# Sample attention of a hybrid decoder step: turned keys leave PSUM through ScalarE and VectorE by turns instead of through ScalarE alone

## The chip, the cores and the metric

The kernel runs on one core of a Trainium2 chip. The metric is the device time of one execution in microseconds (us), taken as the median of several runs. The engines are PE (TensorE, matmuls and transposes), ACT (ScalarE), DVE (VectorE), POOL (GpSimd) and SP (SyncE, which here issues all the DMAs).

## The reference, cut to what matters

The reference is one inference step of a two-layer decoder trunk: 256 prompt tokens, and 8 decoding sequences ("samples") with 8 new tokens each. Every layer projects the tokens with `w_in`, mixes them in three ways (A: dilated window attention, B: an RWKV-7 recurrence, C: grouped-query window attention), applies `w_out` and then a SwiGLU feed-forward part. Everything is float32. The change touches only the attention of the samples, mixers A and C:

```
# per layer; A has 8 heads of 64 and three branches, the cache holds the last 2048 rotated keys and values
for window, dil in ((128, 1), (512, 4), (2048, 16)):
    kg, vg = k_all[:, idx], v_all[:, idx]          # cache and the 8 new rows
    s = einsum('bthd,btjhd->bthj', q, kg) * ATTN_SCALE
    lse = logsumexp(where(valid, s, -inf))
    out = einsum('bthj,btjhd->bthd', exp(s - lse), vg)
# merged over branches by softmax(lse); C: 16 query heads on 2 kv heads, window 128, with sinks
```

## The kernel before

The five engines run programs written out by hand, and semaphores order them. Each layer goes through the same stages: norm, the `w_in` matmuls, the recurrence, the attention of the prompt, the attention of the samples, `w_out`, norm, and the feed-forward matmuls. The weight matmuls take most of the time. The attention of the samples is a stage of some 140 us per layer.

In that stage the 8 samples are taken in four pairs, q = 0 to 3. The cached keys of a pair come from DRAM into `cK` as rows (key position on the partitions). A score matmul needs them with the head dimension on the partitions, so PE turns them: `turn(q, t)` writes up to four 128x128 transposes into one PSUM bank, and a copy brings that bank into one of eight SBUF tiles `ktr`. A pair has 26 turns. Turns 0 to 15 fill 512 columns each, 16 to 23 fill 256, and 24 and 25 (mixer C) fill 128. Over all pairs and both layers they have a running number g, and turn g uses bank 4 + g % 2, so even turns have bank 4 and odd turns bank 5. Four turns and their four tiles make a group for A; `score(q, group)` multiplies the queries with the four tiles into banks 0 to 3, and the seventh group does so for C with two tiles.

PE's order is given by `keys` and `values`:

- `keys(q)`: turns 0 to 3, then waits for the queries (`qbd`) and, for q > 0, for VectorE to have read the scores of the pair before (`smb`); then for each group the four turns of the next group and the scores of this one. `select(q - 2)` stands ahead of group 3's scores.
- `values(q)`: turns the exponentials and multiplies them with the cached values.
- The whole: `keys(0)`, `keys(1)`, `values(0)`, `keys(2)`, `values(1)`, `keys(3)`, `values(2)`, then the last `select` and `values(3)`.

In the kernel before, ScalarE makes every copy out of banks 4 and 5 (`key_tiles`, L758 to L767). It waits for the turn (`ktp`) and for the scores that last used the tile (`sc`), copies, and counts `ktc`. Turn g waits for `ktc` to reach g - 1 (L1534), which means that copy g - 2 has left the bank. `score` waits for its tiles' copies (L1548, L1554). In `key_tiles(1)` ScalarE makes the exponentials of pair 0 ahead of turns 4 and 8 (`exps(0, ...)`, L769 on); those of later pairs come after the copies of `values`.

VectorE in that stage does `scores(q)` (L1153: scale and mask the scores out of PSUM into SBUF, count `smb`, take the maxima, count `bnm`, on which `exps` waits), `weighted(q)` (L1169: scale the products of `values(q)`, count `om`, on which `select(q)` waits) and `outputs(q)` (L1182: copy what `select(q)` made). Its order before is `scores(0)`, then for each q `outputs(q - 1)`, `scores(q + 1)`, `weighted(q)`.

SP issues the loads: keys of a pair two ahead when `ktp` says that the tile has been turned (`next_keys`, L445), values when `pvq` says that the values before have been used (`next_values`, L451). All issues stand in one queue.

Of the kernel before, what the change touches and what calls it, by code (L numbers as in the profile page):

```python
# [37 lines left out]
P = 128  # L38
# [3 lines left out]
NB = 8  # L42
# [128 lines left out]
def build(nc, I, O, at):  # L171
    ctx = ExitStack()
    with ctx:
# [111 lines left out]
        def C(name, rows=P, cols=None):  # L285
# [7 lines left out]
            tok tokc exd G Gc et Z Zc TZ TW TA TAc NV NVc TNV U Uc Sm SP Y Yc mz mk U1 U1c ux Se SF So Soc  # L293
            gn gnc ysq gv vr sd rn gsd grn xl xs keep kf cl drr bl vx TT WZ rk2 xrs sqd ssd hlp hpp qp qp0 bz kb et0 E1 NT RB tnv rw rot rotc kv kvc qz qbd
            S sm nmx pex pn PT ptc O oc
            rope snk ktp ktc sc bS smb bnm bex pt2 ptd pvq om sel bo mix dve act fin fint finc fina out souts pool""".split()
        sem = {n: ctx.enter_context(nc.semaphore("s_" + n)) for n in names}
        segs = segments()
        block = ctx.enter_context(nc.Block())
# [14 lines left out]
        TURNS, GROUPS = 26, 7  # L314
# [275 lines left out]
        def _(act):  # L590
# [54 lines left out]
            for l in range(DEPTH):  # L645
# [110 lines left out]
                        act.activation(pT[rows, tile, 0:SEQ], PS[rows, 4 + par2, 0:SEQ], ACT.Copy).then_inc(sem["oc"], 1)  # L756

                def key_tiles(q):  # L758
                    for t in range(TURNS):
                        if q == 1 and t in (4, 8):  # L760
                            exps(0, t == 4)
                        g = TURNS * (4 * l + q) + t
                        n = QUADS[t // 8][1] * P if t < 24 else P
                        take("ktp")
                        if g >= 8:
                            act.wait_ge(sem["sc"], group_of(g - 8) + 1)
                        act.activation(ktr[g % 8][:, 0:n], PS[:, 4 + g % 2, 0:n], ACT.Copy).then_inc(sem["ktc"], 1)  # L767
# [58 lines left out]
        def _(dve):  # L826
# [304 lines left out]
            def attention(l):  # L1131
                for u in range(24 + 1):
                    if u < 24:
                        take("S")
                        x = psm[u % 3]
                        if u >= 3:
                            dve.wait_ge(sem["PT"], 24 * l + u - 2)
                        done(stt(x[:], PS[:, u % 2, 0:384], SCALE, C("maskA" if u < 8 else "maskC"), ALU.mult, ALU.add), "sm")  # L1138
                        dve.tensor_reduce(nm[u % 3][:, 0:1], x[:, 0:P], AX_X, ALU.max, negate=True)
                        done(dve.tensor_reduce(nm[u % 3][:, 1:2], x[:, P:384], AX_X, ALU.max, negate=True), "nmx")  # L1140
                    if u >= 1:
                        v = u - 1
                        take("pex")
                        if v >= 8:
                            done(tt(sums[v % 3][:], sums[v % 3][:], psk[v % 3][:], ALU.add))
                        done(dve.reciprocal(sums[v % 3][:], sums[v % 3][:]))
                        y = psm[v % 3]
                        ts(y[:, 0:P], y[:, 0:P], sums[v % 3][:, 0:1], None, ALU.mult)
                        done(ts(y[:, P:384], y[:, P:384], sums[v % 3][:, 1:2], None, ALU.mult), "pn")
                dve.wait_ge(sem["PT"], 24 * (l + 1))  # L1150
                dve.wait_ge(sem["O"], 24 * (l + 1))

                def scores(q):  # L1153

                    x, y, i = smA[q % 2], smC[q % 2], q % 2
                    take("bS")
                    if q >= 2:
                        dve.wait_ge(sem["pt2"], 4 * (4 * l + q - 1))
                    for k in range(3):
                        n = 512 if k < 2 else 256  # L1160
                        stt(x[:, 512 * k:512 * k + n], PS[:, k, 0:n], SCALE, C("oldA")[:, 512 * k:512 * k + n], ALU.mult, ALU.add)
                    stt(x[:, 1280:1344], PS[:, 2, 256:320], SCALE, C("newA")[:, 64 * q:64 * q + 64], ALU.mult, ALU.add)
                    ps = PS[:, 3, 0:384].rearrange("p (b k) -> p b k", b=2)
                    stt(y[:, :, 0:P], ps[:, :, 0:P], SCALE, C("oldC").unsqueeze(1).broadcast_to([P, 2, P]), ALU.mult, ALU.add)
                    done(stt(y[:, :, P:192], ps[:, :, P:192], SCALE, C("newC")[:, 128 * q:128 * q + 128].rearrange("p (b k) -> p b k", b=2), ALU.mult, ALU.add), "smb")
                    dve.tensor_reduce(snm[i][:, 0:1], x[:], AX_X, ALU.max, negate=True)
                    done(dve.tensor_reduce(snm[i][:, 1:3], y[:], AX_X, ALU.max, negate=True), "bnm")

                def weighted(q):  # L1169

                    i = q % 2
                    take("bex")
                    done(tt(ssu[i][:, 1:3], ssu[i][:, 1:3], ssk[i][:], ALU.add))
                    done(dve.reciprocal(ssu[i][:], ssu[i][:]))
                    take("pvq", 3)
                    v3 = lambda z: z.rearrange("p (h d) -> p h d", h=4)
                    stt(v3(om[:]), v3(PS[:, 6, 0:256]), ssu[i][:, 0:1], C("headof").unsqueeze(2).broadcast_to([P, 4, HD]), ALU.mult, ALU.mult)
                    for b2 in range(2):
                        a = stt(omC[:, b2], PS[:, 7, b2 * P:(b2 + 1) * P], ssu[i][:, 1 + b2:2 + b2], C("headones"), ALU.mult, ALU.mult)
                    done(a, "om")  # L1180

                def outputs(q):  # L1182
                    take("sel")
                    o = SEQ + 2 * TS * q
                    for hf in range(2):
                        dve.tensor_copy(pT[:, QA + 2 * hf:QA + 2 * hf + 2, o:o + 2 * TS],
                                        PS[:, 7, 256:320].rearrange("p (f h t) -> p h f t", f=2, h=2)[:, hf])
                    for b2 in range(2):
                        a = dve.tensor_copy(pT[:, QC:QC + 8, o + b2 * TS:o + b2 * TS + TS],
                                            PS[:, 7, 320 + 64 * b2:384 + 64 * b2].rearrange("p (i t) -> p i t", i=8))  # L1190
                    done(a, "bo")
                scores(0)
                for q in range(NB // 2):
                    if q:
                        outputs(q - 1)
                    if q < NB // 2 - 1:
                        scores(q + 1)
                    weighted(q)

                dve.wait_ge(sem["oc"], 24 * (l + 1))  # L1200
                take("hh", 4)
                for g, t0 in enumerate((QA, BR)):
                    tt(hl[:, 4 * g:4 * g + 4, 0:SEQ], pT[:, t0:t0 + 4, 0:SEQ], hh[:, 4 * g:4 * g + 4, 0:SEQ].bitcast(F32), ALU.subtract)  # L1203
                outputs(NB // 2 - 1)
                split(start_of(l, "out"), 0, KT)
                for g, t0 in enumerate((QA, BR, QC, QC + 4)):
                    take("hh")
                    done(tt(hl[:, 4 * g:4 * g + 4, SEQ:TOK], pT[:, t0:t0 + 4, SEQ:TOK], hh[:, 4 * g:4 * g + 4, SEQ:TOK].bitcast(F32), ALU.subtract), "mix")
# [34 lines left out]
        def _(pe):  # L1243
# [240 lines left out]
            def attention(l):  # L1484
# [40 lines left out]
                def turn(q, t):  # L1525
                    g = TURNS * (4 * l + q) + t
                    bank = PS[:, 4 + g % 2, :]
                    if t < 24:
                        quad, j = t // 8, t % 4
                        b2, f = j // 2, j % 2 * 2 + t // 4 % 2  # L1530
                        if t % 8 == 0:
                            pe.wait_ge(sem[f"cK{quad}"], 64 * (4 * l + q + 1))
                    if t >= 2 or q:
                        pe.wait_ge(sem["ktc"], g - 1)  # L1534
                    if t < 24:
                        k0, n = QUADS[quad]
                        for k in range(n):
                            a = tr(bank[:, k * P:(k + 1) * P], cK[b2][:, k0 + k, f * P:(f + 1) * P])
                    else:
                        a = tr(bank[:, 0:P], ckc[t - 24][:])  # L1540
                    a.then_inc(sem["ktp"], 1)

                def score(q, group):
                    g0 = TURNS * (4 * l + q) + 4 * group
                    if group < 6:
                        quad, fi = group // 2, group % 2
                        n = QUADS[quad][1] * P
                        pe.wait_ge(sem["ktc"], g0 + 4)  # L1548
                        for j in range(4):
                            b2, fh = j // 2, j % 2  # L1550
                            a = mm(PS[32 * j:32 * j + 32, quad, 0:n], qdA[q % 2][:, 2 * fh + fi, b2, 32 * fh:32 * fh + 32],
                                   ktr[(g0 + j) % 8][:, 0:n], fi == 0, fi == 1)
                    else:
                        pe.wait_ge(sem["ktc"], g0 + 2)  # L1554
                        for b2 in range(2):
                            a = mm(PS[:, 3, b2 * 192:b2 * 192 + P], qdC[q % 2][:, b2].rearrange("p k i t -> p (k i t)"), ktr[(g0 + b2) % 8][:, 0:P])
                    a.then_inc(sem["sc"], 1)
# [143 lines left out]
```

## Time and profile before

| what | value |
|---|---|
| runs of the kernel before (3) | 3682.26, 3684.76, 3685.82 us; median 3684.76 us |
| the profiled execution: its own time | 3688.05 us |
| its span, first to last instruction | 3686.1 us |
| mean granted TensorE clock | 0.955 of full speed |
| PE busy | 3380.4 us (92%) |
| DVE busy | 2020.6 us (55%) |
| ACT busy | 1174.3 us (32%) |
| POOL busy | 173.1 us (5%) |

The span is what the trace covers; the execution's own time has 1.95 us more around it. Busy shares are means over stages with different limits, so what the change does is to be read in the stage of the samples' attention, which stands twice in the span (from about 632 to 774 us and from about 2448 to 2589 us). Groups named PE are matmuls and transposes, PEld are the loads of their stationary operand; L1250 is the helper through which all plain matmuls go, L1251 the one for all transposes, so these are told apart by their tiles (`PS<-con,cK` is a turn, `PS<-ktr,qdA` a score). In a row of the timeline, "x8" says how many instructions were merged (eight transposes are two turns), and the brackets hold the idle time of the engine ahead of the row and what ended it.

### The profile page before, as it was taken

The page shows a single profiled execution, that of the slowest core. Times are in us where ns is not written, and L with a number is a line of the kernel's source. Part 1 is how long each engine was busy: PE and PEld are TensorE (multiplying, and loading weights), DVE is VectorE, ACT ScalarE, POOL GpSimd, SP SyncE. Part 2 cuts the span into 40 slices and gives each one's busy share as a digit, 9 for nine tenths or more (in the row PEclk, how much of TensorE's full clock was granted, in tenths as well). Part 3 has the DMA queues.
Part 4 walks back from the last instruction along what each step waited for, and adds up shares of the span by engine and source line. Part 5 has one row for each costly group of instructions (what it writes and reads, how often), then busy time and mean ns, then how long its engine had stood idle before and what let it go on. Part 6 is the DMA issues. An engine that isn't in the chain of part 4 may idle for free.

```text
span 3686.1 us, 57974 instructions
## 1 busy us (share of the span) xinstructions
PE 3380.4 (92%) x23190; PEld 3168.6 (86%) x23190; DVE 2020.6 (55%) x2382; ACT 1174.3 (32%) x1445; POOL 173.1 (5%) x254
## 2 busy tenths in 40 slices
PE   5997888888999999999969978788889999999997
PEld 4996865577999999999969967555889999999997
DVE  4336756146666455564543375742566664655645
ACT  3223117533332232222222231274233222222222
POOL 1002011000000000000010020210000000000000
PEclk7998979999999999999989988899999999999999
DMA  5561004764555555555455600067645545555553
GB/s 159 148 148 35 1 2 170 270 168 111 148 156 145 140 160 138 158 148 141 133 139 150 139 1 1 14 219 274 145 120 144 153 137 159 148 140 158 140 149 115
DMA packets 846030, 490.48 MB, mean 133 GB/s; under 512 B 96336, under 2 KB 822880, under 8 KB 845152
## 3 DMA queue, kind: packets, MB, share of 16 engines
q1 hardware_dynamic: 845920, 488.97, 47.8%
q8 instruction: 75, 1.23, 0.1%
q14 instruction: 35, 0.29, 0.0%
HBM read 480.79 MB, written 8.12 MB: 133 GB/s over the span
## 4 chain that ended last, share of the span: by engine, by line
PE 84%; DVE 9%; ACT 3%; issue 2%; DMA 1%; SPq 1%; POOL 0%; DVEq 0%; ACTq 0%
PE PS L1250 81%; PE PS L1251 3%; DVE ht L924 1%; ACT ktr L767 1%; DMA cV<-in_cache_a_v 1%; ACT psm L738 0%; DVE xm L968 0%; DMA sink<-in_c_sink 0%; DVE psm L1138 0%; DVE WT L1030 0%; DVE WT L1031 0%; DVE wl L842 0%; DVE hl L1203 0%; ACT ppt L749 0%; SPq L392 0%
## 5 line engine op out<-in xcount | busy, mean ns | idle before, releaser
L1250 PE MATMUL PS<-hh,wh 128*128 128x320 f32 x4480 | 1392.7, 311 | 93.2 <-DVE wl L842 49.7
L1250 PE MATMUL PS<-hl,wh 128*128 128x320 f32 x4480 | 1390.7, 310 | 0.0
L1250 PE MATMUL PS<-hh,wl 128*128 128x320 f32 x4480 | 1390.3, 310 | 0.0
L601 ACT ACTIVATE wh<-raw 128x2048 fp32r<-128x2048 f32 (+1 forms) x408 | 711.9, 1745 | 1357.1 <-PE PS L1250 1333.2
L842 DVE TENSOR_TENSOR wl<-raw,wh 128x2048 fp32r<-128x2048 f32 (+1 forms) x408 | 849.0, 2081 | 213.7 <-ACT wh L601 206.1
L1250 PEld LDWEIGHTS PS<-hh,wh 128*128 128x128 f32 x4480 | 846.9, 189 | 97.7 <-DVE wl L842 52.1
L1250 PEld LDWEIGHTS PS<-hl,wh 128*128 128x128 f32 x4480 | 847.0, 189 | 0.0
L1250 PEld LDWEIGHTS PS<-hh,wl 128*128 128x128 f32 x4480 | 846.7, 189 | 0.0
L1250 PE MATMUL PS<-ah,wh 128*128 128x320 f32 x1408 | 435.1, 309 | 0.0
L1250 PE MATMUL PS<-al,wh 128*128 128x320 f32 x1408 | 435.1, 309 | 0.0
L1250 PE MATMUL PS<-ah,wl 128*128 128x320 f32 x1408 | 435.1, 309 | 0.0
L1250 PEld LDWEIGHTS PS<-ah,wh 128*128 128x128 f32 x1408 | 264.3, 188 | 0.0
L1250 PEld LDWEIGHTS PS<-al,wh 128*128 128x128 f32 x1408 | 264.3, 188 | 0.0
L1250 PEld LDWEIGHTS PS<-ah,wl 128*128 128x128 f32 x1408 | 264.3, 188 | 0.0
L861 DVE TENSOR_TENSOR xT<-xT,PS 128x320 f32 (+1 forms) x160 | 78.1, 488 | 324.6 <-PE PS L1250 324.6
L875 DVE RECIPROCAL gt<-gt 128x320 f32<-128x320 f32 x88 | 189.5, 2153 | 3.0
L873 DVE TENSOR_SCALAR gt<-ge 128x320 f32<-128x320 f32 x88 | 28.8, 327 | 280.7 <-ACT ge L612 280.7
L612 ACT ACTIVATE ge<-PS 128x320 f32<-128x320 f32 x88 | 38.5, 437 | 442.2 <-PE PS L1250 442.2
L857 DVE COPY pT<-PS 128x320 f32 (+1 forms) x72 | 35.4, 492 | 224.8 <-PE PS L1250 224.8
L1251 PEld LDWEIGHTS PS<-con,cK 128*128 128x128 f32 x640 | 70.3, 145 | 68.0 <-ACT ktr L767 39.3
L885 DVE TENSOR_TENSOR ah<-gt,PS 128x320 f32 (+1 forms) x88 | 42.9, 488 | 140.2 <-PE PS L1250 140.2
L767 ACT ACTIVATE ktr<-PS 128x512 f32<-128x512 f32 (+2 forms) x208 | 94.6, 504 | 72.1 <-PE PS L1251 72.1
(311 smaller groups left out, 2733.4 us busy)
## 6 DMA issues: line engine op xcount, KB each, us to landing
raw<-in_w_gate SPq DMA_DIRECT2D x88, 1024.0 KB, 5.6
raw<-in_w_up SPq DMA_DIRECT2D x88, 1024.0 KB, 5.7
raw<-in_w_down SPq DMA_DIRECT2D x128, 704.0 KB, 4.9
raw<-in_w_in SPq DMA_DIRECT2D x56, 1024.0 KB, 5.7
cK<-in_cache_a_k SPq DMA_DIRECT2D x80, 512.0 KB, 6.3
cV<-in_cache_a_v SPq DMA_DIRECT2D x80, 512.0 KB, 7.8
raw<-in_w_in SPq DMA_DIRECT2D x32, 512.0 KB, 6.0
raw<-in_w_out SPq DMA_DIRECT2D x32, 512.0 KB, 4.6
```

The source lines that it names most:

```text
L601: act.activation(wh[j][:, 0:kts], raw[j][:, 0:kts], ACT.Copy).then_inc(sem["wh"], 1)
L612: act.activation(ge[:], PS[:, 0, 0:TOK], ACT.Exp, scale=-1.0).then_inc(sem["gexp"], 1)
L767: act.activation(ktr[g % 8][:, 0:n], PS[:, 4 + g % 2, 0:n], ACT.Copy).then_inc(sem["ktc"], 1)
L842: tt(wl[j][:, 0:kts], raw[j][:, 0:kts], wh[j][:, 0:kts].bitcast(F32), ALU.subtract).then_inc(sem["wl"], 1)
L857: dve.tensor_copy(pT[:, bass.ds(2 * i + (tile0 + j), 1), :].rearrange("p o t -> p (o t)"), PS[:, j, 0:TOK]).then_inc(sem["ev"], 1)
L861: tt(x, x, PS[:, j, 0:TOK], ALU.add).then_inc(sem["ev"], 1)
L873: ts(gt[:], ge[:], 1.0, None, ALU.add).then_inc(sem["act"], 1)
L875: dve.reciprocal(gt[:], gt[:]).then_inc(sem["act"], 1)
L885: tt(hi, gt[:], PS[:, 1, 0:TOK], ALU.mult).then_inc(sem["act"], 1)
L924: a = stt(ht[g % 3][:, k], xT[:, 4 * g + k], par[:, g0 + 4 * g + k:g0 + 4 * g + k + 1], rsb[:], ALU.mult, ALU.mult)
L1250: mm = lambda out, lhsT, rhs, start=True, stop=True: pe.matmul(out, lhsT, rhs, start=start, stop=stop, skip_group_check=True)
L1251: tr = lambda out, x: pe.transpose(out, x, con[0:x.shape[0], at["ident"][0]:at["ident"][0] + x.shape[0]])
```

## The change

ScalarE's `key_tiles` keeps the even turns. VectorE gets a `key_tiles` of its own for the odd turns, with a semaphore `ktv`. In VectorE's order, `key_tiles(0)` comes ahead of `scores(0)`, and `key_tiles(q + 1)` ahead of `scores(q + 1)`; `outputs(q - 1)`, which stood ahead of `scores(q + 1)`, moves into `key_tiles(q + 1)` behind turn 19. PE's turn waits for the semaphore of its own parity, and each `score` waits for both semaphores.

```diff
 # ScalarE
                 def key_tiles(q):
-                    for t in range(TURNS):
+                    for t in range(0, TURNS, 2):
                         if q == 1 and t in (4, 8):
                             exps(0, t == 4)
...
-                        take("ktp")
+                        act.wait_ge(sem["ktp"], g + 1)
...
                         act.activation(ktr[g % 8][:, 0:n], PS[:, 4 + g % 2, 0:n], ACT.Copy).then_inc(sem["ktc"], 1)
 # VectorE
+                def key_tiles(q):
+                    for t in range(1, TURNS, 2):
+                        g = TURNS * (4 * l + q) + t
+                        n = QUADS[t // 8][1] * P if t < 24 else P
+                        dve.wait_ge(sem["ktp"], g + 1)
+                        if g >= 8:
+                            dve.wait_ge(sem["sc"], group_of(g - 8) + 1)
+                        dve.tensor_copy(ktr[g % 8][:, 0:n], PS[:, 4 + g % 2, 0:n]).then_inc(sem["ktv"], 1)
+                        if t == 19 and q >= 2:
+                            outputs(q - 2)
+
+                key_tiles(0)
                 scores(0)
                 for q in range(NB // 2):
-                    if q:
+                    if q < NB // 2 - 1:
+                        key_tiles(q + 1)
+                        scores(q + 1)
+                    elif q:
                         outputs(q - 1)
-                    if q < NB // 2 - 1:
-                        scores(q + 1)
                     weighted(q)
 # TensorE, turn and score
-                        pe.wait_ge(sem["ktc"], g - 1)
+                        pe.wait_ge(sem["ktc" if g % 2 == 0 else "ktv"], g // 2)
...
-                        pe.wait_ge(sem["ktc"], g0 + 4)
+                        pe.wait_ge(sem["ktc"], g0 // 2 + 2)
+                        pe.wait_ge(sem["ktv"], g0 // 2 + 2)
...
-                        pe.wait_ge(sem["ktc"], g0 + 2)
+                        pe.wait_ge(sem["ktc"], g0 // 2 + 1)
+                        pe.wait_ge(sem["ktv"], g0 // 2 + 1)
```

## Rows read from the trace of the kernel before

**Rows 1.** The page: the span.

```profile
span 3686.1 us, 57974 instructions
```

**Rows 2.** Busy time of each engine over the samples' attention, layer 0 and layer 1.

```profile
core 0: us, PE busy (x) PEld busy (x) DVE busy (x) ACT busy (x) POOL busy (x), PEclk, DMA share, GB/s
631.60:774.00 142.40, 116.91 (x1060) 71.98 (x1060) 30.99 (x71) 72.89 (x163) 9.48 (x26) 0.95 0.71 242
2447.60:2589.00 141.40, 115.79 (x1060) 71.61 (x1060) 30.89 (x71) 72.76 (x163) 9.48 (x26) 0.95 0.70 244
```

**Rows 3.** Waits of the whole span: total us, times, longest us.

```profile
ACT ktr L767 <- PE PS L1251: 72.1, 106, 3.0
...
PE PS L1251 <- ACT ktr L767: 19.4, 55, 2.9
```

**Rows 4.** Timeline, one group in keys(2) of layer 0: start, us, engine.

```profile
693.38 1.09 PE L1251 MATMUL PS<-con,cK 128*128 128x128 f32 x8
694.07 1.09 ACT L767 ACTIVATE ktr<-PS 128x512 f32<-128x512 f32 x2 [0.98 <-PE PS L1251]
...
694.72 1.15 PE L1251 MATMUL PS<-con,cK 128*128 128x128 f32 x8 [0.25 <-ACT ktr L767]
```

**Rows 5.** Chain that ended last, the same stretch: start, us, what.

```profile
694.07 0.61 ACT ktr L767
694.67 0.04 issue
```

**Rows 6.** Copies out of PSUM by shape: busy us, mean ns.

```profile
L1067 DVE COPY tnv<-PS 128x512 f32<-128x512 f32 x4 | 2.8, 692 | 10.4 <-PE PS L1250 10.4
...
L1096 DVE COPY yy<-PS 128x256 f32<-128x256 f32 x2 | 0.8, 425 | 0.2
...
L767 ACT ACTIVATE ktr<-PS 128x512 f32<-128x512 f32 x128 | 70.0, 595 | 47.1 <-PE PS L1251 47.1
...
L767 ACT ACTIVATE ktr<-PS 128x256 f32<-128x256 f32 x64 | 21.1, 381 | 21.4 <-PE PS L1251 21.4
```

**Rows 7.** Timeline, VectorE beside keys(2)'s first turns, layer 0.

```profile
687.83 0.60 DVE L1179 SCALAR_TENSOR_TENSOR omC<-PS,ssu,con 128x128 f32<-128x128 f32 x2
687.91 1.08 ACT L767 ACTIVATE ktr<-PS 128x512 f32<-128x512 f32 x2 [3.02 <-PE PS L1251]
...
688.56 1.15 PE L1251 MATMUL PS<-con,cK 128*128 128x128 f32 x8 [0.25 <-ACT ktr L767]
```

**Rows 8.** Timeline, the beginning of keys(1) in layer 0.

```profile
653.40 1.15 PE L1251 MATMUL PS<-con,cK 128*128 128x128 f32 x8 [0.25 <-ACT ktr L767]
...
656.19 0.54 DVE L1167 TENSOR_REDUCE snm<-smC 128x2 f32<-128x384 f32 x1
656.77 1.42 ACT L774 ACTIVATE smA<-smA,snm 128x1344 f32<-128x1344 f32 x1 [1.58 <-DVE snm L1167]
...
658.81 1.97 PE L1251 MATMUL PS<-con,cK 128*128 128x128 f32 x8 [2.91 <-ACT ktr L767]
...
660.71 1.94 PE L1250 MATMUL PS<-ktr,qdA 128*32 128x512 f32 x8
...
662.58 2.50 PE L1251 MATMUL PS<-con,cK 128*128 128x128 f32 x12
...
665.23 0.66 PE L1251 MATMUL PS<-con,cK 128*128 128x128 f32 x4 [0.16 <-ACT ktr L767]
```

**Rows 9.** Granted clock in that stretch, columns as in Rows 2.

```profile
664.00:664.50 0.50, 0.50 (x4) 0.27 (x3) 0.00 (x0) 0.33 (x1) 0.00 (x0) 0.50 1.05 426
664.50:665.00 0.50, 0.50 (x5) 0.34 (x4) 0.00 (x0) 0.42 (x1) 0.00 (x0) 0.99 0.99 410
```

**Rows 10.** Chain: where values(0) begins; behind the copy of turn 2 in keys(2).

```profile
677.84 0.46 PE PS L1251 x4
...
689.85 0.14 issue
```

**Rows 11.** Chain: the end of the stage in layer 0.

```profile
753.90 10.97 DMA cV<-in_cache_a_v
```

More of the change, by code:

```diff
@@ L295, in build @@
             S sm nmx pex pn PT ptc O oc
-            rope snk ktp ktc sc bS smb bnm bex pt2 ptd pvq om sel bo mix dve act fin fint finc fina out souts pool""".split()
+            rope snk ktp ktc ktv sc bS smb bnm bex pt2 ptd pvq om sel bo mix dve act fin fint finc fina out souts pool""".split()
         sem = {n: ctx.enter_context(nc.semaphore("s_" + n)) for n in names}
```

## The prediction, made before the change was run

> **What bounds the kernel now.** I read four views, from the whole down to one handoff. The span is 3686.1 us [rows 1]; the execution itself took 3688.05 us, 1.95 more, and the median of the three runs is 3684.76, that is 3.29 below the profiled one. The sum below is made on 3688.05 and then carried over to the median. 0.2%, about what a measurement of this kernel can tell from no change, is 7.4 us.
>
> The busy times by stretch come next [rows 2]. The stage is 142.4 and 141.4 us long, PE is busy for 116.9 and 115.8 of it, ScalarE for 73 and VectorE for 31. So PE sets the stage, and VectorE has room in total. Then the waits [rows 3]: over the whole span PE idled 19.4 us, in 55 pieces, until a key copy was done. This is all that the change can win back. ScalarE idled 72.1 us, in 106 pieces, ahead of its key copies, until PE had turned something. Here the reader should see the point on which all hangs: the engine that is to be relieved is the one that waits.
>
> The timeline of one group shows why [rows 4]. PE turns a and b (693.38 to 694.47). ScalarE starts copying a at 694.07, after 0.98 us with nothing to do. PE starts turn c, which needs a's bank, at 694.72. The chain has the same in pieces [rows 5]: copy of a 0.61 us from 694.07, 0.04 us until PE sees it. The 0.25 us for which PE stands there are thus one copy's latency, seen between two turns of the same bank. A second engine doesn't shorten it: turn c still waits for a, still on ScalarE, and that copy had no copy queued ahead of it.
>
> **The change part by part.**
>
> *Even turns, 104 copies, stay on ScalarE.* Same instruction, same wait of PE. ScalarE was idle ahead of 106 of its 208 copies [rows 3], about one of each pair, and by the timeline that is the first, the even one (0.98 us of idle ahead of the one shown [rows 4]). It already began when its turn landed, so taking the odd copies away frees no even one. 0 us.
>
> *Odd turns, 104 copies, go to VectorE.* A copy of 128x512 out of PSUM costs 692 ns there against 595 on ScalarE, one of 128x256 425 against 381 [rows 6]. But VectorE starts when b lands, and needn't wait for the copy of a. Before: ScalarE's two copies end at 694.07 + 1.09 = 695.16, so turn d may start at 695.16 + 0.04 = 695.20. After: b lands at 693.38 + 1.09 = 694.47, VectorE starts at 694.51, ends 0.69 later at 695.20, and d may start at 695.24. That is 0.04 us later. The turn itself wouldn't start much before 695.2: turn a takes 0.65 us from its start to where its copy begins less 0.04, and d lands at 694.72 + 1.15 = 695.87, so it started near 695.22. So d is delayed by 0 to 0.04 us. Allowing 0.05 us for a handoff to VectorE that these rows don't show, the bounds are 0 and 0.09; below nothing is excluded, since VectorE's copy ends no earlier than ScalarE's did. I take 0.03, between "absorbed" and "all of it". In a pair's 26 turns there are five places where a pair of 512-column turns follows another without scores between (turns 0 to 7 three, 8 to 11 one, 12 to 15 one); four pairs of samples and two layers make 40. 40 x 0.03 = +1.2 us, bounds 0 and 3.6. With 256 columns VectorE's extra is 0.04 us per copy and its start is earlier by ScalarE's 0.38, so I put these at nothing: the odd copy is ready ahead of the even one's successor.
>
> On that price the rows and a rule can be weighed. The rows say 97 ns more for 512 columns and 44 ns more for 256 [rows 6]. The Trainium skill (Perfetto Trace Analysis, Optimizing Scalar/DVE Operations) speaks against the change: reaching PSUM costs VectorE about 125 ns per instruction and ScalarE about 51. By the page alone the difference would be 74 ns, an estimate, d would be ready 0.02 us later and not 0.04, and the 40 places would cost at most 0.8 us instead of 1.6.
>
> *keys(1) against scores(0).* This is the one place where VectorE isn't free. PE ends keys(0) and goes straight on to keys(1) while VectorE handles scores(0) until 656.19 + 0.54 = 656.73 [rows 8]. Before, ScalarE copied turns 0 to 3 meanwhile. After, the copy of turn 1 stands behind scores(0): it ends at 656.77 + 0.69 = 657.46, and turn 3, which ran near 653.95 [rows 8], starts at 657.50. Queued behind it are turns 4 to 7 and the first scores. Before, PE stood later instead: 2.91 us ahead of turn 6, whose bank waited for ScalarE, busy with the exponentials from 656.77 [rows 8]. So one stall takes the place of another, and what counts is when PE is back on its old course. I use turn 11, which began at 665.23, as the mark. After the stall PE ran at 1.2 GHz, half clock, until 664.5 [rows 9]: eight transposes took 1.97 us, so a turn 0.98, and the scores 1.94 [rows 8].
>
> After, three courses. (a) Half clock until 664.5 as before: turns 3 to 7 take 657.50 + 5 x 0.98 = 662.4, the scores until 664.3, turn 8 is at full clock until 664.9, its copy until 665.5, turn 10 until 666.1, so turn 11 starts at 666.1, +0.9. (b) Half clock for as long after the restart as before (664.5 - 658.81 = 5.7 us, so until 663.2): turns until 662.4, scores until 663.8, turn 11 at 665.6, +0.4. (c) Full clock throughout: turns 3 to 7 with their copies until 660.85, scores until 661.85, turn 8's copy, behind ScalarE's second block of exponentials, until 663.1, turn 11 at 663.65, -1.6. I take (b), the nearest to the row, in both layers: +0.8 us, bounds -3.2 and +1.8.
>
> *keys(2) and keys(3) against weighted(0) and weighted(1).* weighted ends at 687.83 + 0.60 = 688.43, so the copy of turn 1 runs from 688.47 to 689.16 and turn 3 may start at 689.20; before, ScalarE's pair ended at 688.99 and turn 3 began about 0.5 us into the pair from 688.56, at 689.06 [rows 7]. About +0.14 at four places, +0.5 us, bounds 0 and 0.6.
>
> *outputs moved behind turn 19.* PE makes select directly behind that turn, so the wait for it is short, and next on VectorE is the copy of turn 21, which PE reaches only after the scores of a whole group (1.06 to 1.15 us per pair of turns or group, [rows 4]). 0 us; without that cover, the four small copies would cost some half microsecond at each of four places.
>
> *The second wait ahead of each score.* 56 scores now wait for two semaphores, both long satisfied, since their copies belong to the group before. The nearest row: behind turn 2 of keys(2), where PE passes further waits ahead of turn 4, it took 0.14 us to go on instead of 0.04 [rows 5, 10]. There PE was idle; ahead of a score it is busy with the turn before, which hides 0.1 us. 0 us, bounds 0 and 56 x 0.10 = 5.6.
>
> *What follows the stage.* It ends with a wait for the last values: 10.97 us from their issue [rows 11]. They are issued when values(2) is through, so a shift of PE's keys passes to the end in full, either way.
>
> Sum: 1.2 + 0.8 + 0.5 = +2.5 us, so 3690.6 for the profiled execution and 3684.76 + 2.5 = **3687.3 us** for the median.
>
> **The rivals.**
>
> *Faster: the pairs drain side by side and PE's waits go.* The Trainium skill (PSUM — Partial Sum Buffer, Specifications (TRN2)) has ScalarE and VectorE reading PSUM in parallel at full bandwidth as long as their banks differ, and banks 4 and 5 do. Were PE's pauses due to two copies that share one engine, all 19.4 us [rows 3] would go: 3684.76 - 19.4 = 3665.4. Against it speaks that ScalarE idles ahead of each pair [rows 3, 4], and that the wait ahead of turn c ends with the first copy of the pair and not with the second [rows 5]. It would decide from 9.9 us gained, 0.13 in each of 40 places and both long stalls besides. Chance 0.04.
>
> *Slower: the clock stays low in keys(1).* PE now stands 3.5 us right behind turn 2, and then goes on with short pauses. If the half clock holds not until 664.5 but through the rest of keys(1), 13.3 us more to where values(0) begins [rows 10], work that keeps PE busy for 82% of the time (116.9 of 142.4 [rows 2]) takes that share again: about +10 us a layer. 3684.76 + 2.5 + 20 = 3707. For it: half clock did hold for 5.7 us of unbroken work [rows 8, 9]. Against it: PE's pauses are the same 0.25 us as before, at which the clock returned. It decides from about 5 us of half clock beyond 664.5 per layer. Chance 0.05.
>
> *Slower: the second wait shows.* All 56 at 0.10 us: 3684.76 + 2.5 + 5.6 = 3692.9, just beyond 0.2%. For it: the 0.14 us of [rows 10]. Against it: PE reaches these waits while a turn still runs. It decides when at least 4.9 of the 5.6 us show. Chance 0.06.
>
> **How the numbers follow.** The forecast as worked out, within 0.2% of before, has 0.83. The rivals have 0.04, 0.05 and 0.06, and 0.02 is left for what I haven't seen. With the second wait's 0.06 and the 0.02 counted as slower, this makes faster 0.04, same 0.83, slower 0.13. The bounds of the unknown costs are 0 - 3.2 + 0 + 0 = -3.2 and 3.6 + 1.8 + 0.6 + 5.6 = +11.6, so 3681.6 to 3696.4; not all upper ends will come together, and the other rivals are left outside: **3681 to 3695 us**.
>
> **What would show it.** In the profile after: ScalarE's ktr group with 104 and VectorE's with 104 instructions, the latter near 692 ns for 512 columns; PE's pauses ahead of even turns unchanged near 0.25 us, their sum still near 19; a pause of about 3.5 us ahead of turn 3 of keys(1) in each layer, ended by VectorE, in place of the 2.9 ahead of turn 6; small waits of odd turns for VectorE. It would be wrong if the pauses ahead of even turns shrank, if VectorE's copies or handoffs made odd turns wait 0.15 us or more, or if the half clock held longer than before.

## The result: 0.1 to 0.2% slower, more than forecast

| comparison | kernel before, median (executions) | changed kernel, median (executions) | ratio, 95% interval |
|---|---|---|---|
| first | 3685.70 us (14) | 3695.63 us (14) | 1.0021 [1.0014, 1.0029] |
| again, on the chip of later runs | 3688.05 us (21) | 3692.87 us (11) | 1.0012 [1.0003, 1.0021] |

The forecast was +2.5 us, within 0.2% of before (7.4 us), in a range up to 3695. The ratios make +7.7 us (5.2 to 10.7) and +4.4 us (1.1 to 7.7). So the sign is that of the sum, the size is two to three times as large, and the first median lies 0.6 us above the range, in a comparison whose kernel before lies 0.9 us above the median that the forecast started from.

The profiled execution took 3690.84 us, 2.79 more than that of before. 104 instructions have moved from ScalarE (1445 before, 1341 now) to VectorE (2382 and 2486). In the changed kernel's trace, groups of copies by shape, columns as in [rows 6]:

```profile
L1199 DVE COPY ktr<-PS 128x512 f32<-128x512 f32 x64 | 44.3, 692 | 61.3 <-PE PS L1264 61.1
L767 ACT ACTIVATE ktr<-PS 128x512 f32<-128x512 f32 x64 | 38.2, 597 | 77.0 <-PE PS L1264 77.0
L1199 DVE COPY ktr<-PS 128x256 f32<-128x256 f32 x32 | 13.6, 425 | 24.6 <-PE PS L1264 24.6
L767 ACT ACTIVATE ktr<-PS 128x256 f32<-128x256 f32 x32 | 12.3, 384 | 32.1 <-PE PS L1264 32.1
```

The prices are those of the stand-ins in [rows 6], and neither engine gets slower by the other's reading a neighbouring bank. Both now idle ahead of nearly every copy. The waits of the whole span, which answer to [rows 3] (matmuls have line L1263 and transposes L1264 in the changed file):

```profile
ACT ktr L767 <- PE PS L1264: 115.1, 104, 4.7
...
DVE ktr L1199 <- PE PS L1264: 89.8, 98, 4.1
...
PE PS L1264 <- ACT ktr L767: 10.4, 41, 0.3
...
PE PS L1264 <- DVE ktr L1199: 7.0, 4, 3.4
```

ScalarE waited for PE 72.1 us ahead of its key copies before, the two engines together now wait 204.9. PE's own wait fell from 19.4 us to 10.4 + 7.0. The longest wait for ScalarE is 0.3 us now where it was 2.9, since that stall (5.8 us over both layers) now stands in the last row, ended by VectorE, at 3.4 us. The waits for ScalarE lost another 3.2 us, most of it in pauses ahead of turns 4 and 6, and nothing was won by that, as the account of the odd turns below shows. The group that answers to [rows 4]:

```profile
693.17 1.09 PE L1264 MATMUL PS<-con,cK 128*128 128x128 f32 x8
693.86 0.60 ACT L767 ACTIVATE ktr<-PS 128x512 f32<-128x512 f32 x1 [1.77 <-PE PS L1264]
694.29 0.69 DVE L1199 COPY ktr<-PS 128x512 f32<-128x512 f32 x1 [1.33 <-PE PS L1264]
...
694.51 1.19 PE L1264 MATMUL PS<-con,cK 128*128 128x128 f32 x8 [0.25 <-ACT ktr L767]
```

The two copies now overlap. PE still pauses 0.25 us ahead of turn c, for the copy of a. And the pair c, d takes 1.19 us where it took 1.15: d is 0.04 later. The beginning of keys(1), as in [rows 8]:

```profile
656.12 0.54 DVE L1167 TENSOR_REDUCE snm<-smC 128x2 f32<-128x384 f32 x1
656.70 0.69 DVE L1199 COPY ktr<-PS 128x512 f32<-128x512 f32 x1
...
657.45 3.64 PE L1264 MATMUL PS<-con,cK 128*128 128x128 f32 x16 [3.36 <-DVE ktr L1199]
...
661.83 1.07 PE L1263 MATMUL PS<-ktr,qdA 128*32 128x512 f32 x8
```

The stall is where it was forecast, ahead of turn 3, behind VectorE's work on the first scores. Behind it 16 transposes take 3.64 us, turn 7 and the scores (1.07 us) run at full clock again. The granted clock there, columns as in [rows 2]:

```profile
660.00:661.00 1.00, 1.00 (x7) 0.81 (x5) 0.50 (x1) 0.05 (x1) 0.00 (x0) 0.64 0.00 0
```

Half clock, 1.2 GHz, until about 660.7 (0.72 us at 0.50 and 0.28 at 1.00 make 0.64). Stretch by stretch in layer 1 (keys(0), keys(1), values(0), keys(2)), first before, then after; columns as in [rows 2]:

```profile
2447.62:2468.11 20.49, 18.63 (x147) 11.39 (x147) 0.00 (x0) 11.76 (x26) 0.00 (x0) 1.00 0.59 209
2468.11:2493.67 25.56, 21.16 (x148) 12.82 (x148) 4.29 (x8) 14.45 (x33) 1.93 (x12) 0.87 0.63 221
2493.67:2503.20 9.53, 8.48 (x113) 5.17 (x112) 4.63 (x10) 4.84 (x13) 1.92 (x12) 1.00 0.42 112
2503.20:2524.49 21.29, 19.49 (x159) 12.34 (x155) 1.55 (x7) 11.76 (x26) 0.00 (x0) 1.00 1.02 393
```

```profile
2447.06:2467.93 20.87, 19.23 (x146) 11.37 (x147) 7.53 (x13) 6.59 (x13) 0.00 (x0) 1.00 0.61 217
2467.93:2492.97 25.04, 20.30 (x149) 12.73 (x148) 11.82 (x21) 9.16 (x20) 1.93 (x12) 0.93 0.61 215
2492.97:2504.07 11.10, 10.05 (x114) 5.82 (x113) 4.63 (x10) 4.84 (x13) 1.93 (x12) 0.85 0.32 98
2504.07:2525.77 21.70, 20.13 (x158) 12.31 (x155) 9.08 (x20) 6.59 (x13) 0.00 (x0) 1.00 1.02 397
```

keys(0) is 0.38 us longer (0.28 in layer 0), keys(2) and keys(3) 0.41 and 0.42, keys(1) 0.52 shorter, with a clock that returned sooner (0.93 against 0.87). values(0), which the change doesn't touch, is 1.57 us longer in layer 1, at a clock of 0.85; in layer 0 it is 9.53 as before.

### The profile page after: what moved, and what is told of

Its sections match the earlier page's. It is cut to its first block, busy times and chain, and to the rows that moved or that the text cites. A ratio compares the mean times of both kernels' runs of the same rounds, so it can differ in the third digit from the quotient of the medians.

```text
span 3688.9 us, 58023 instructions
## 1 busy us (share of the span) xinstructions
PE 3392.4 (92%) x23190; PEld 3176.2 (86%) x23190; DVE 2080.0 (56%) x2486; ACT 1132.8 (31%) x1341; POOL 173.3 (5%) x254
## 4 chain that ended last, share of the span: by engine, by line
PE 84%; DVE 10%; ACT 3%; issue 2%; DMA 1%; SPq 1%; DVEq 0%; ACTq 0%
PE PS L1263 81%; PE PS L1264 3%; DVE ht L924 1%; ACT ktr L767 1%; DMA cV<-in_cache_a_v 1%; DMA sink<-in_c_sink 0%; DVE xm L968 0%; ACT psm L738 0%; DVE psm L1138 0%; DVE WT L1030 0%; DVE WT L1031 0%; DVE rsb L916 0%; DVE wl L842 0%; ACT ppt L749 0%; DVE ht L912 0%
## 5 line engine op out<-in xcount | busy, mean ns | idle before, releaser
L1263 PE MATMUL PS<-hh,wh 128*128 128x320 f32 x4480 | 1394.1, 311 | 91.0 <-DVE wl L842 48.5
L1263 PE MATMUL PS<-hl,wh 128*128 128x320 f32 x4480 | 1392.2, 311 | 0.0
L1263 PE MATMUL PS<-hh,wl 128*128 128x320 f32 x4480 | 1391.9, 311 | 0.0
L1263 PEld LDWEIGHTS PS<-hh,wh 128*128 128x128 f32 x4480 | 848.5, 189 | 95.3 <-DVE wl L842 50.9
L1263 PEld LDWEIGHTS PS<-hl,wh 128*128 128x128 f32 x4480 | 848.3, 189 | 0.0
L1263 PEld LDWEIGHTS PS<-hh,wl 128*128 128x128 f32 x4480 | 847.9, 189 | 0.0
L1263 PE MATMUL PS<-ah,wh 128*128 128x320 f32 x1408 | 435.1, 309 | 0.0
L1263 PE MATMUL PS<-al,wh 128*128 128x320 f32 x1408 | 435.1, 309 | 0.0
L1263 PE MATMUL PS<-ah,wl 128*128 128x320 f32 x1408 | 435.1, 309 | 0.0
L1263 PEld LDWEIGHTS PS<-ah,wh 128*128 128x128 f32 x1408 | 264.3, 188 | 0.0
L1263 PEld LDWEIGHTS PS<-al,wh 128*128 128x128 f32 x1408 | 264.3, 188 | 0.0
L1263 PEld LDWEIGHTS PS<-ah,wl 128*128 128x128 f32 x1408 | 264.3, 188 | 0.0
L1264 PEld LDWEIGHTS PS<-con,cK 128*128 128x128 f32 x640 | 70.0, 145 | 69.9 <-ACT ktr L767 31.2
L1264 PE MATMUL PS<-con,cK 128*128 128x128 f32 x640 | 100.3, 291 | 20.0 <-ACT ktr L767 10.4
```

The costliest lines, as they stand in the source:

```text
L1263: mm = lambda out, lhsT, rhs, start=True, stop=True: pe.matmul(out, lhsT, rhs, start=start, stop=stop, skip_group_check=True)
L1264: tr = lambda out, x: pe.transpose(out, x, con[0:x.shape[0], at["ident"][0]:at["ident"][0] + x.shape[0]])
```

## The experiments

Theory A: the change loses by odd copies that land later. Theory B: it loses by the stall in keys(1) and what the clock does behind it. Under both lies the reading that decides whether such a split can gain: PE's 0.25 us pauses are one copy's latency between two turns of the same bank, not a shortage of copying engines.

### The semaphores alone

```diff
 # ScalarE makes all copies; VectorE's order as before; PE waits as in the change
-                    for t in range(0, TURNS, 2):
+                    for t in range(TURNS):
...
-    .then_inc(sem["ktc"], 1)
+    .then_inc(sem["ktv" if t % 2 else "ktc"], 1)
```

> All 208 copies and VectorE's order as before, but with the two semaphores and the second wait ahead of each score; the arithmetic is unchanged. If the wait costs nothing (my forecast): within 1 us of before, and no gap between a turn and the score behind it in the trace. If the second wait shows: up to +5.6 us (56 waits of 0.10 us). If the measured +7.7 us of the change come from something that any edit of these programs brings: about +7 us here too.

Measured: ratio 0.9993 [0.9984, 1.0002]. keys(0) to keys(3) take what they took before (20.50, 25.56, 21.28, 21.28 us in layer 0). The second wait costs nothing that a trace or 11 executions show.

### The stall alone

```diff
 # ScalarE: all turns but 1 and 3 of the second pair
+                    for t in [t for t in range(TURNS) if q != 1 or t not in (1, 3)]:
 # VectorE: these two, ahead of scores(1); the rest of its order as before
+                    if q == 0:
+                        key_tiles(1)          # for t in (1, 3)
```

> ScalarE makes all copies but those of turns 1 and 3 of the second pair, which VectorE makes behind the scores of the first: the one stall of the change without the rest. Theory A (the change loses by odd copies that land later, 0.04 to 0.1 us in 40 places): this one is not slower than before, -1 to +1 us, as keys(1) took 25.03 us with the change and 25.57 before in the profiles. Theory B (it loses by this stall, which leaves the clock low for longer in most executions than in the profiled one): +5 to +8 us here. In the trace: a pause of 3.4 us ahead of turn 3 in place of the 2.9 ahead of turn 6.

Measured: 0.9993 [0.9984, 1.0002]. Layer 1, keys(1) and values(0):

```profile
2477.52:2502.46 24.94, 20.21 (x148) 12.72 (x148) 5.68 (x10) 13.50 (x31) 1.93 (x12) 0.93 0.61 217
2502.46:2513.59 11.13, 10.08 (x114) 5.81 (x113) 4.63 (x10) 4.84 (x13) 1.93 (x12) 0.85 0.34 97
```

The stall brings the shorter keys(1) and the longer values(0) of layer 1, and keys(2) is back at 21.28. In sum it costs nothing measurable: theory B, as a loss of 5 us or more by itself, falls. (The profiled execution, 3700.06 us, is the slowest of the eleven, whose median is 3688.26. It is 12.7 us longer than that of before in the stretches ahead of, between and behind the two stages, where the code is the same, so only the stage is read from it.)

### The change without the stall

```diff
 # ScalarE also copies turns 0 to 3 of the second pair, VectorE begins there with turn 5
+                    for t in [t for t in range(TURNS) if t % 2 == 0 or (q == 1 and t < 4)]:
...
+                    for t in range(5 if q == 1 else 1, TURNS, 2):
```

> The change, but ScalarE copies turns 0 to 3 of the second pair, so that nothing stands behind the scores of the first. Theory A: still +3 to +7 us; theory B: 0 to +2 us, what the odd copies cost by the profile (keys(2) and keys(3) 21.70 us against 21.28, keys(0) 20.8 against 20.5). keys(1) back at about 25.5 us by both.

Measured: 0.9996 [0.9987, 1.0006]. keys(0) in layer 0, keys(2) in layer 0, and keys(1) and values(0) in layer 1:

```profile
630.00:650.77 20.77, 19.11 (x147) 11.37 (x147) 7.52 (x13) 6.59 (x13) 0.00 (x0) 1.00 0.60 217
...
685.88:707.57 21.69, 20.14 (x158) 12.31 (x155) 9.08 (x20) 6.59 (x13) 0.00 (x0) 1.00 1.02 401
2466.78:2489.74 22.96, 18.61 (x148) 11.35 (x148) 10.43 (x19) 10.03 (x22) 1.93 (x12) 1.00 0.72 248
2489.74:2499.28 9.54, 8.49 (x114) 5.17 (x113) 4.63 (x10) 4.84 (x13) 1.93 (x12) 1.00 0.37 113
```

The odd copies cost what they cost in the change (keys(0) 20.77, keys(2) 21.69), and the long values(0) is gone with the stall. keys(1) was 25.58 us in layer 0 and 22.96 in layer 1, the same instructions without half clock. The time isn't measurably above before, so theory A alone, at +3 us or more, isn't borne out either: the interval ends at +2.2 us.

### The engines swapped

```diff
 # ScalarE: odd turns; VectorE: even turns; each with the other's semaphore
-                    for t in range(0, TURNS, 2):      # ScalarE
+                    for t in range(1, TURNS, 2):
...
-                    for t in range(1, TURNS, 2):      # VectorE
+                    for t in range(0, TURNS, 2):
```

The exponentials of the first pair move to turns 5 and 9, and `outputs` behind turn 18.

> Even turns by VectorE, odd turns by ScalarE. If PE's pause ahead of turn c is one copy's latency (my reading): each such pause grows from 0.25 to 0.35 us for 512 columns and to 0.30 for 256, so keys(2) and keys(3) take 21.3 + 5 x 0.10 + 2 x 0.04 = 21.9 us and the whole gets about 4 us slower than before by this alone, 1 to 2 more than with the change, and a stall now ahead of turn 2. If the two engines' working side by side is what counts, no matter which has which: the same as the change to 0.5 us.

Measured: 1.0020 [1.0011, 1.0029]. The timeline, at the beginning of keys(1) and in the middle of keys(2):

```profile
664.49 5.19 PE L1264 MATMUL PS<-con,cK 128*128 128x128 f32 x24 [4.27 <-DVE ktr L1199]
...
706.34 1.09 PE L1264 MATMUL PS<-con,cK 128*128 128x128 f32 x8 [0.35 <-DVE ktr L1199]
...
709.31 0.66 PE L1264 MATMUL PS<-con,cK 128*128 128x128 f32 x4 [0.30 <-DVE ktr L1199]
```

The pauses are 0.35 and 0.30 us, 0.25 plus the 0.10 that VectorE's copy is longer at 512 columns, and 0.26 plus 0.04 at 256; keys(2) takes 22.19 us, 0.3 more than I had expected: the pause ahead of its turn 2 is 0.91 us, since the copy of turn 0 now stands behind `weighted`. The pause is the latency of the even turn's copy, on whichever engine. At 22.19 - 21.28 = +0.9 us for each of keys(2) and keys(3), with keys(0) (+0.3 in layer 0, +0.4 in layer 1) and keys(1) (+0.2), this kernel's keys lose 4.8 us over both layers; measured are 7.4 (4.1 to 10.7). (The profiled execution, 3708.42 us, is again the slowest of the eleven, and 15.6 us of its excess over before lie outside the two stages.)

### The change again, and with PE kept busy in the stall

```diff
 # PE, keys(q), on top of the change
+                        if q == 1 and t == 3:
+                            for k in range(26):
+                                tr(PS[:, 7, 0:P], ident)
                         turn(q, t)
```

> The changed kernel once more, on the chip on which the three below run. If what the first timing showed belongs to the kernel: ratio near 1.002 again, +5 to +10 us, at a mean granted clock about 0.001 below that of the kernel before. If it belonged to the chip or the day: +1 to +3 us, which is what the profiled pieces add up to (keys(0) +0.3, keys(1) -0.5, keys(2) and keys(3) +0.4 each, per layer).

> The change, with 26 useless transposes of the identity into bank 7, which is free there, ahead of turn 3 of the second pair: PE waits as long as with the change, but is busy. Theory B (the stall costs by the clock that falls behind it): keys(1) takes about 23 us instead of 25, values(0) 9.5 always, and the kernel is 5 to 8 us faster than the change, at or a little below the time of before. Theory A (odd copies): no more than 2 us faster than the change.

Measured on one chip: 1.0012 [1.0003, 1.0021] for the change, 1.0004 [0.9995, 1.0014] with the 26 transposes, which compute nothing that is used. The +4.4 us of the change lie between the two expectations, and the clock was 0.0007 lower, so this doesn't tell the kernel from the chip or the day. The change again had 11.10 us for values(0) in layer 1, as in its first profile. With PE busy, in order keys(1) and values(2) of layer 0 and values(1) of layer 1:

```profile
651.51:675.62 24.11, 21.64 (x174) 14.21 (x174) 11.81 (x21) 9.16 (x20) 1.93 (x12) 1.00 0.64 225
738.01:751.28 13.27, 11.08 (x121) 6.77 (x121) 5.63 (x13) 4.84 (x13) 0.00 (x0) 0.87 0.25 82
...
2526.52:2537.61 11.09, 10.10 (x114) 5.83 (x113) 4.63 (x10) 4.84 (x13) 0.00 (x0) 0.85 0.60 216
```

keys(1) keeps full clock and takes 24.1 us, 0.9 less than with the change (I had expected 2), and values(0) of layer 1 is back at 9.53. But two other stretches of values now fall to 0.87 and 0.85 of the clock, and lose 1.6 us each (13.27 against 11.69 before, 11.09 against 9.48). What was won in one place was lost in others, and the two kernels' intervals overlap: the 5 to 8 us expected by theory B aren't there.

### A third bank for the turns

```diff
 # the kernel before; ScalarE alone copies
-    bank = PS[:, 4 + g % 2, :]
+    bank = PS[:, 4 + t % 3, :]                       # and the same in the copy
...
-                    if t >= 2 or q:
-                        pe.wait_ge(sem["ktc"], g - 1)
+                    if t == 2 and q >= 2:
+                        pe.wait_ge(sem["om"], 4 * l + q - 1)     # bank 6 has been read
+                    if t >= 3:
+                        pe.wait_ge(sem["ktc"], g - 2)
```

> The kernel before, all copies on ScalarE, but turns go round banks 4, 5 and 6 (bank 6 is free while keys are turned, once the products of two pairs ago have been read), so a turn waits for the copy three turns back and not two. My reading (PE's pauses are one copy's latency between two turns of one bank, and ScalarE has room): the seven pauses of 0.25 us per pair go, keys(0), keys(2) and keys(3) get 1.5 to 1.8 us shorter, the kernel 8 to 14 us faster. Rival (ScalarE's copying rate is the bound, as splitting it supposes): no change, the pauses stay.

Measured: 0.9949 [0.9935, 0.9962], -18.8 us (-24.0 to -14.0), more than the 8 to 14 expected. Layer 0, keys(0), keys(1), values(0), keys(2):

```profile
630.94:648.64 17.70, 17.62 (x147) 11.48 (x147) 0.00 (x0) 11.19 (x26) 0.00 (x0) 1.00 0.68 245
648.64:669.75 21.11, 17.79 (x149) 11.45 (x148) 4.29 (x8) 13.61 (x33) 1.93 (x12) 1.00 0.71 259
669.75:680.90 11.15, 10.10 (x113) 5.68 (x113) 4.62 (x10) 4.84 (x13) 1.92 (x12) 0.85 0.34 104
680.90:699.68 18.78, 18.51 (x158) 12.42 (x155) 1.55 (x7) 11.30 (x26) 0.00 (x0) 1.00 1.01 392
```

A group of four turns in keys(0), by the timeline:

```profile
635.89 2.00 PE L1251 MATMUL PS<-con,cK 128*128 128x128 f32 x16
```

PE is busy for 17.62 of 17.70 us in keys(0). ScalarE makes the same 26 copies there, in 11.19 of these 17.70 us. So ScalarE was never the bound. keys(2) lost 2.5 us, more than its seven pauses: four turns in a row take 2.00 us where before two pairs with the pause took 1.09 + 0.25 + 1.15 = 2.49 [rows 4]. keys(1), which I had left out, lost 4.5 us, at full clock throughout. Against that, values(0) and values(2) of both layers ran in part at half clock and took 1.6 us more each.

### Both engines with three banks

The change with that bank rule; an even turn then waits for `ktv`, an odd one for `ktc`, of three turns back.

> The change (even turns by ScalarE, odd by VectorE) with the three banks of the run before. If the bank, not the engine, was the bound: keys(2) and keys(3) take 18.8 us as with three banks and ScalarE alone, keys(0) 17.7, so the second engine adds nothing; keys(1) is not shorter than with ScalarE alone (21.1 us), since turn 1's copy stands behind the first scores and turn 4 waits for it. In all 0 to 6 us slower than the three banks alone, some 12 to 18 us faster than before. If ScalarE's rate had become the bound with three banks: keys(2) and keys(3) below 18.3 us and 3 us or more faster than the three banks alone.

Measured: 0.9947 [0.9930, 0.9964]. Layer 0, keys(0), keys(1) and keys(2):

```profile
626.68:644.39 17.71, 17.63 (x146) 11.50 (x147) 7.52 (x13) 6.59 (x13) 0.00 (x0) 1.00 0.69 248
644.39:666.87 22.48, 18.95 (x149) 12.94 (x148) 11.72 (x21) 9.16 (x20) 1.93 (x12) 0.92 0.65 239
...
676.40:695.16 18.76, 18.50 (x158) 12.44 (x155) 9.08 (x20) 6.59 (x13) 0.00 (x0) 1.00 1.02 395
```

keys(0) and keys(2) are the same to 0.02 us with one engine and with two. keys(1) is 1.4 us longer with two, with a stall of 3.45 us ahead of turn 4.

### Three banks, and the waits at the first score

```diff
 # PE, keys(q): no wait ahead of turn 4
-                    take("qbd")
-                    if q:
-                        pe.wait_ge(sem["smb"], 4 * l + q)
                     for group in range(GROUPS):
...
+                        if group == 0:
+                            take("qbd")
+                            if q:
+                                pe.wait_ge(sem["smb"], 4 * l + q)
                         score(q, group)
 # ScalarE
-                        if q == 1 and t in (4, 8):
-                            exps(0, t == 4)
+                        if q == 1 and t in (8, 12):
+                            exps(0, t == 8)
```

> As the three banks, and in keys(q) the waits for the queries and for the scores of the pair before stand ahead of the first score instead of ahead of turn 4, and ScalarE makes the exponentials of the first pair ahead of turns 8 and 12 instead of 4 and 8. If the 2.9 us stall of keys(1) is made by that order alone: no pause over 0.5 us in keys(1), which takes 18 to 20 us instead of 25.6 at full clock; the kernel 18 to 26 us faster than before. If the keys' loads or the first scores are late next: keys(1) 20 to 24 us, 10 to 18 us faster.

Measured: 0.9914 [0.9901, 0.9928], -31.7 us (-36.5 to -26.6), more than the 18 to 26 expected: median 3657.62 us beside 3688.05 for the kernel before, faster than both kernels of this case. keys(1) and values(0) in layer 0:

```profile
648.79:666.97 18.18, 17.77 (x149) 11.41 (x148) 4.29 (x8) 13.50 (x33) 1.94 (x12) 1.00 0.84 299
666.97:676.50 9.53, 8.48 (x113) 5.16 (x113) 4.62 (x10) 4.84 (x13) 1.93 (x12) 1.00 0.40 126
```

keys(1) went from 25.57 us to 18.18, where PE is busy for all but 0.4. The stall was made by the order of the work, PE's waits and ScalarE's exponentials together (which of the two moves matters wasn't tested apart), and the clock stays up.

### The same with the odd turns on VectorE

The split on top, but with turns 0 to 7 of the second pair on ScalarE, so that nothing waits behind the first scores; VectorE's turn 9 there also waits for ScalarE's odd copies before it.

> The fastest version so far (three banks, waits at the first score) with odd turns on VectorE, but for turns 0 to 7 of the second pair, so that none stands behind the first scores. If the second engine has nothing to add where no engine is waited for: within 2 us of the version with ScalarE alone, 0.985 to 0.993 of before. If it still helps where ScalarE makes the exponentials (a pause of 0.34 us ahead of turn 11): 1 to 3 us faster than that.

Measured: 0.9916 [0.9899, 0.9932]. keys(0), keys(1) and keys(2) take 17.66, 18.01 and 18.75 us against 17.70, 18.18 and 18.77. The second engine has nothing to give here either.

## Why the forecast held in its main mechanism and fell short in its size

- **Even turns, forecast 0.** Right: in keys(0), keys(2) and keys(3) the even turns up to turn 6 start when they did, and the pauses ahead of turns 2, 10 and 14 are as long as before. The swap and the third bank show that they are the latency of one copy on one bank.
- **Odd turns, forecast +1.2 us.** A copy behaves as forecast: VectorE's starts when its turn lands and ends 0.04 us after ScalarE's would have. How the delays add up was wrong. The weight loads of the turns in keys(2) of layer 0, from the first turn to the first scores, before and after:

```profile
687.21 0.85 PEld L1251 LDWEIGHTS PS<-con,cK 128*128 128x128 f32 x8 [0.41 <-issue]
...
689.96 0.86 PEld L1251 LDWEIGHTS PS<-con,cK 128*128 128x128 f32 x8 [0.49 <-issue]
691.30 0.91 PEld L1251 LDWEIGHTS PS<-con,cK 128*128 128x128 f32 x8 [0.49 <-ACT ktr L767]
692.38 0.16 PEld L1250 LDWEIGHTS PS<-ktr,qdA 128*32 128x32 f32 x8 [0.17 <-issue]
```

```profile
686.70 0.86 PEld L1264 LDWEIGHTS PS<-con,cK 128*128 128x128 f32 x8 [0.41 <-issue]
...
688.70 0.42 PEld L1264 LDWEIGHTS PS<-con,cK 128*128 128x128 f32 x4 [0.24 <-DVE ktr L1199]
689.45 0.42 PEld L1264 LDWEIGHTS PS<-con,cK 128*128 128x128 f32 x4 [0.33 <-issue]
...
690.79 0.42 PEld L1264 LDWEIGHTS PS<-con,cK 128*128 128x128 f32 x4 [0.23 <-ACT ktr L767]
691.58 0.42 PEld L1264 LDWEIGHTS PS<-con,cK 128*128 128x128 f32 x4 [0.37 <-DVE ktr L1199]
692.17 0.16 PEld L1263 LDWEIGHTS PS<-ktr,qdA 128*32 128x32 f32 x8 [0.17 <-ACT ktr L767]
```

  Turns 4 and 6 begin 2.75 and 4.09 us after the first turn in both kernels: an even turn waits for ScalarE's copy, and a late odd turn ahead of it only eats into PE's pause. Most of the 3.2 us of shorter pauses is this. But a late odd turn is copied late, and so delays the next odd turn. Turns 3, 5 and 7 are 0.16, 0.20 and 0.30 us late here (0.08, 0.11 and 0.21 in keys(0) of layer 0), and only turn 7, the last ahead of the scores, passes its delay on: the scores begin after 5.47 us where it was 5.17. Turns 11 and 15 add 0.04 each. So in place of five separate delays of 0.03 there is one of 0.2 to 0.3 and two of 0.04. A delay of 0.15 us or more was one of the prediction's signs of being wrong, and so were shorter pauses ahead of even turns; both came, by this one omission. keys(0), keys(2) and keys(3) grew by 0.28 to 0.42 us each, 2.3 us over both layers (with the 0.5 put down to `weighted` in it), where 30 of the 40 places and `weighted` had 0.9 + 0.5. On the price, the page that spoke against the change (the Trainium skill, Perfetto Trace Analysis, Optimizing Scalar/DVE Operations) gives its 125 and 51 ns as engine-busy times. The 74 ns between them aren't the difference of these copies' durations, which is 95 ns at 512 columns and 41 at 256, so the measurement decides.
- **keys(1), forecast +0.8 us, bounds -3.2 and +1.8.** The stall came as written, 3.36 us ahead of turn 3 in place of 2.9 ahead of turn 6. The clock was back at about 660.7, earlier than in the course that I took; the piece became 0.5 us shorter per layer.
- **outputs and the second wait, forecast 0.** Right; the second wait alone is not slower than before.
- **Not in the sum: the clock in stretches that the change doesn't touch.** values(0) of layer 1 took 1.57 us more at half clock, in both profiles of the change and in the run with the stall alone, and not in the three without the stall (before, the semaphores alone, the change without the stall). The swapped kernel, which has a longer stall, hadn't it either (9.53 us), so the stall isn't enough to bring it. Nor is it needed: with three banks and ScalarE alone the longest pause of keys(1) is 2.5 us, and values(0) was slow in both layers. Why a stretch is hit stays open; most kernels here have one profile each.
- **The sum, and luck in it.** 2.3 - 1.1 + 1.6 = 2.8 us lies near the +2.5 of the forecast by luck: the forecast had 1.4 for the first, 1.1 for the second (0.8, and 0.3 for the odd turns of keys(1)) and nothing for the third. That 2.8 is also the difference of the two profiled executions is luck again, since the rest of them isn't equal. From the end of values(2) to the first matmul of `w_out`, layer 0, before and after:

```profile
750.00:777.44 27.44, 12.57 (x128) 7.58 (x128) 11.97 (x20) 11.21 (x16) 5.63 (x2) 0.81 0.88 251
```

```profile
750.32:776.00 25.68, 12.87 (x128) 7.66 (x128) 11.97 (x20) 11.21 (x16) 5.63 (x2) 0.75 0.89 266
```

  This end of the stage is 1.8 us shorter, and the stretches ahead of, between and behind the two stages are 1.5 us longer. In the second profile of the changed kernel the same pieces make 2.8 us again, but the whole is 5.66 above the execution of before. So the forecast's "passes to the end in full" can't be read from one pair of profiles: the end of the stage alone moves by more than the shift.
- **The rivals.** "Side by side" did not come: the Trainium skill (PSUM — Partial Sum Buffer, Specifications (TRN2)) says that both engines read PSUM at full bandwidth when their banks differ, the trace agrees (692 and 597 ns while they overlap), and no even turn started sooner by it. (Its condition was summed wrongly: 0.13 us in 40 places and two stalls of 2.9 make 11.0 us and not 9.9; 0.10 a place would do.) "The clock stays low in keys(1)" didn't happen, "the second wait shows" neither.
- **Open: the rest.** The comparisons say +4.4 and +7.7 us, the pieces that both profiles of the change share make 2.8. That lies inside the second comparison's interval and 2.4 below the lower end of the first's. Mean granted clocks over the executions were 0.9523 and 0.9532 with the change, 0.9535 and 0.9539 with the kernel before beside later runs. Among that kernel's own 33 and 21 executions, 0.001 less clock goes with 2.0 and 1.9 us more. A clock lower by about 0.001 thus fits some 2 us, part of which is already in the 2.8. Neither the stall alone nor the odd copies alone are measurably slower, and the intervals, 2 to 3 us wide to each side, are too wide to say how the two add up.

## What to carry to other kernels

Before a second engine is put to a job, look at who waits: if the engine to be relieved idles ahead of its instructions, what hurts is the latency between two uses of one buffer, and another buffer takes that away where another engine can't. If the new engine's copy is slower, follow its delay from one use of its buffer to the next, up to the last one ahead of the work that needs them all. Look next at what the helping engine is doing at the one moment when it isn't free; a short instruction behind a long one costs the whole of the long one. With PE's share this high, also look at the granted clock in the stretches that weren't touched.

## What the runs showed of the hardware that I had not expected

Copies out of PSUM differ between the two engines mainly by their rate: from 256 to 512 columns VectorE's grew by 692 - 425 = 267 ns (1.04 ns a column) and ScalarE's by 597 - 384 = 213 ns (0.83 ns). The values stretches, which hold a pause of 0.74 us and shorter ones, ran either wholly at 2.4 GHz or for a part at 1.2 GHz, in the same code: 9.53 us or 11.1 for values(0), 11.69 or 13.3 for values(2). Which ones, changed with edits elsewhere (values(0) of layer 1 with the change; values(2) of layer 0 and values(1) of layer 1 with PE busy in the stall; values(0) and values(2) of both layers with three banks and ScalarE alone).
